# Attention units of two decoder layers: pairs of heads interleaved on TensorE and ScalarE, and rounds of a top-128 selection placed among the units

**Profiler page.** One profiled execution on the slowest core, in us unless ns is written; L12 is line 12 of the kernel. 1 busy time (PEld: TensorE's weight loads), 2 busy tenths in 40 slices (PEclk: granted clock), 3 DMA queues, 4 the chain that ended last, 5 costly groups with the idle time before them and its releaser, 6 DMA issues.

```text
span 3876.7 us, 84760 instructions
## 1 busy us (share of the span) xinstructions
PE 3660.2 (94%) x35674; PEld 2289.7 (59%) x35674; DVE 1584.5 (41%) x3424; ACT 791.5 (20%) x1801; POOL 726.9 (19%) x621
## 2 busy tenths in 40 slices
PE   5999999999989889899999999999999999999998
PEld 4544444445547777774443434455888844558887
DVE  1421211226466666662221223742535337425454
ACT  2210000011035655552000011152000011610000
POOL 3200000000024444430000000001444300023433
PEclk8999999999999999999999999999999999999999
DMA  9279999983210000003799991101222211012221
GB/s 373 109 285 357 348 364 361 345 338 121 86 64 18 17 14 18 17 14 152 312 428 428 429 424 65 56 33 44 87 87 87 88 52 65 23 44 87 87 87 44
DMA packets 56341, 626.20 MB, mean 162 GB/s; under 512 B 5904, under 2 KB 9232, under 8 KB 20496
## 3 DMA queue, kind: packets, MB, share of 16 engines
q1 hardware_dynamic: 49664, 599.41, 39.1%
q0 software_dynamic: 3968, 14.16, 1.3%
q10 hardware_dynamic: 2448, 8.91, 0.6%
HBM read 604.37 MB, written 18.09 MB: 161 GB/s over the span
## 4 chain that ended last, share of the span: by engine, by line
PE 83%; DVE 6%; issue 4%; DMA 3%; ACT 2%; DVEq 1%; ACTq 1%; SPq 0%; PEld 0%; PEldq 0%
PE bank L944 67%; PE bank L1438 11%; DMA work<-slabs 2%; DMA ring<-slabs 1%; PE bank L972 1%; PE bank L1820 1%; PE bank L1833 1%; PE bank L1493 1%; DVE hx L2590 1%; ACTq L2470 1%; ACT work L2469 1%; DVE work L2566 0%; DVE resc L2813 0%; DVE work L2575 0%; DVE work L2935 0%
## 5 line engine op out<-in xcount | busy, mean ns | idle before, releaser
L944 PE MATMUL bank<-ring,work 128*32 128x256 f32 (+3 forms) x7002 | 763.1, 437 | 62.7 <-DMA ring<-slabs 54.4
L944 PE MATMUL bank<-work 128*128 128x256 f32 (+7 forms) x3478 | 675.7, 418 | 12.3 <-DVE work L3366 4.8
L944 PEld LDWEIGHTS bank<-ring,work 128*32 128x32 f32 (+2 forms) x7002 | 315.9, 123 | 485.0 <-issue 387.0
L944 PEld LDWEIGHTS bank<-work 128*128 128x128 f32 (+3 forms) x3478 | 424.2, 170 | 242.6 <-issue 182.2
L944 PE MATMUL bank<-hx,ring 128*128 128x512 f32 (+1 forms) x1344 | 483.2, 514 | 5.1 <-DVE hx L2590 2.8
L944 PE MATMUL bank<-work,ring 128*128 128x256 f32 (+1 forms) x1616 | 478.4, 454 | 6.5 <-DVE work L2876 3.4
L944 PEld LDWEIGHTS bank<-work,ring 128*128 128x128 f32 x1616 | 305.4, 190 | 173.0 <-issue 131.2
L944 PEld LDWEIGHTS bank<-hx,ring 128*128 128x128 f32 x1344 | 254.3, 191 | 221.9 <-issue 200.7
L3564 POOL TENSOR_TENSOR work<-ring 128x512 f32<-128x512 f32 (+1 forms) x44 | 69.3, 1576 | 1566.6 <-ACT work L2046 1168.8
L2566 DVE TENSOR_TENSOR work<-work,bank 128x256 f32<-128x256 f32 x240 | 91.8, 416 | 384.0 <-ACT work L2544 380.5
L1438 PE MATMUL bank<-work 64*64 64x64 f32 x9216 | 194.0, 225 | 33.2 <-issue 22.7
(11 more groups left out here) (353 smaller groups left out, 4614.3 us busy)
## 6 DMA issues: line engine op xcount, KB each, us to landing
ring<-slabs SPq DMA_DIRECT2D x228, 2048.0 KB, 9.6
work<-slabs SPq DMA_DIRECT2D x48, 2048.0 KB, 18.3
work<-kv SPq DMA_DIRECT2D x18, 384.0 KB, 3.1
kv<-work SPq DMA_DIRECT2D x2, 3072.0 KB, 15.8
kv<-work ACTq DMA_DIRECT2D x6, 512.0 KB, 17.7
resx<-xT SPq DMA_DIRECT2D x1, 2048.0 KB, 11.0
kv<-work POOLq DMA_DIRECT2D x1, 2048.0 KB, 7.1
work<-kv POOLq DMA_DIRECT2D x1, 2048.0 KB, 27.4
```

Source lines behind the costliest of these rows:

```text
L944: return pe.matmul(out, lhsT, rhs, start=(k == 0), stop=(k == n - 1))
```

**Timings so far.**

| | before |
|---|---|
| median of 3 runs (lowest to highest) | 3882.88 us (3878.56 to 3884.18) |
| profiled execution, its own time | 3878.56 us |
| its span in the profile | 3876.7 us |
| TensorE matmul busy | 3660.2 us (94%) |
| VectorE busy | 1584.5 us (41%) |
| ScalarE busy | 791.5 us (20%) |
| GpSimd busy | 726.9 us (19%) |
| granted TensorE clock, mean | 0.99 |

**Task.**

```python
top_k = min(DSA_TOPK, S // 4)            # 128, with S = 512
for l in range(DEPTH):                   # 2 layers
    h = rms_norm(x, norm1[l])
    proj = h @ w_in[l]
    ...
    o_a = causal_block_attention(q_a, k_a, v_a, scale)          # "mla"
    o_b = sliding_window_attention(q_b, k_b, v_b, sinks, scale) # "swa", window 128
    o_c = dsa_attention(q_c, k_c, v_c, qi, ki, c_w, top_k, scale)  # "dsa"
    o_d = causal_block_attention(d_q, d_k, d_v, scale, log_f_cum=cum)  # "fox"
    x = x + concatenate([o_a, o_b, o_c, o_d]) @ w_out[l]
    h2 = rms_norm(x, norm2[l])
    x = x + square(relu(h2 @ w_up[l])) @ w_down[l]

# dsa_attention, one block of 128 queries
rel = relu(einsum('bqhd,bkd->bqhk', qi_blk, k_idx))
score = where(key_pos <= qpos, einsum('bqhk,bqh->bqk', rel, w_blk), -inf)
_, idx = top_k(score, 128)
s = einsum('bqhd,bqkhd->bqhk', q_blk, k[idx]) * scale
p = softmax(where(idx <= qpos, s, -inf));  out = einsum('bqhk,bqkhd->bqhd', p, v[idx])
```

**Change tried.** The order of TensorE's steps within a unit goes from T0 T1 L'0 L'1 T2 T3 L'2 L'3 R A to T0 T1 L'0 L'1 R, the products of heads 0 and 1 with the values, T2 T3 L'2 L'3, the products of heads 2 and 3 (L' is the next unit's). ScalarE's order goes from pt0 pt1 pt2 pt3 exp'0 exp'1 rb exp'2 exp'3 to pt0 pt1 exp'0 exp'1 rb pt2 pt3 exp'2 exp'3. On VectorE, the rounds of the second query block (384 keys) are spread through the last projections; of the 16 rounds of the third block (512 keys), four come before the first unit and twelve go into units 0 to 11, one in each, between the minimum of the next unit's head 1 and that of its head 2. The last operation on the third block's ranks moves into unit 12.

```diff
--- before.py
+++ after.py
@@ -209,15 +209,15 @@
 AT_DVE += [("u", "cqi0"), ("u", "cqi1"), ("lf", 0), ("r", "cqi0"), ("u", "cki"), ("r", "cqi1"), ("lf", 1), ("r", "cki"), ("lf", 2)]
 AT_DVE += _index(1, 0) + _index(1, 1) + [("u", "akr")] + _index(2, 0) + [("u", "bk")] + _index(2, 1) + [("r", "akr"), ("nrm",)]
 AT_DVE += [("u", "bq0"), ("r", "bk")] + _index(3, 0) + [("u", "qr0"), ("u", "qr1"), ("r", "bq0"), ("u", "bq1")] + _index(3, 1)
-AT_DVE += [("r", "qr0"), ("r", "qr1"), ("r", "bq1"), ("keep", 1), ("keep", 2), ("u", "cq0"), ("u", "cq1"), ("r", "cq0")]
-AT_DVE += [("u", "ck0"), ("r", "cq1"), ("u", "ck1"), ("r", "ck0"), ("r", "ck1"), ("keep", 3)] + [("red", 0, _h) for _h in range(HEADS)]
+AT_DVE += [("r", "qr0"), ("r", "qr1"), ("r", "bq1"), ("keep", 1), ("u", "cq0"), ("u", "cq1"), ("r", "cq0")]
+AT_DVE += [("u", "ck0"), ("r", "cq1"), ("u", "ck1"), ("r", "ck0"), ("r", "ck1"), ("keep", 2)] + [("red", 0, _h) for _h in range(HEADS)]
 for _u in range(len(ATTENTION)):
     _more = _u + 1 < len(ATTENTION)
-    AT_PE += [("T", _u, 0), ("T", _u, 1)] + [("L", _u + 1, 0), ("L", _u + 1, 1)] * _more
-    AT_PE += [("T", _u, 2), ("T", _u, 3)] + [("L", _u + 1, 2), ("L", _u + 1, 3)] * _more + [("R", _u), ("A", _u)]
-    AT_ACT += [("pt", _u, _h) for _h in range(HEADS)] + [("exp", _u + 1, 0), ("exp", _u + 1, 1)] * _more + [("rb", _u)]
-    AT_ACT += [("exp", _u + 1, 2), ("exp", _u + 1, 3)] * _more
-    AT_DVE += [("rs", _u)] + [("red", _u + 1, _h) for _h in range(HEADS)] * _more + [("ev", _u)]
+    AT_PE += [("T", _u, 0), ("T", _u, 1)] + [("L", _u + 1, 0), ("L", _u + 1, 1)] * _more + [("R", _u)]
+    AT_PE += [("T", _u, 2), ("T", _u, 3)] + [("L", _u + 1, 2), ("L", _u + 1, 3)] * _more + [("A", _u)]
+    AT_ACT += [("pt", _u, 0), ("pt", _u, 1)] + [("exp", _u + 1, 0), ("exp", _u + 1, 1)] * _more + [("rb", _u)]
+    AT_ACT += [("pt", _u, 2), ("pt", _u, 3)] + [("exp", _u + 1, 2), ("exp", _u + 1, 3)] * _more
+    AT_DVE += [("rs", _u)] + [("red", _u + 1, _h) for _h in range(HEADS)] * _more + [("ev", _u)] + [("keep", 3)] * (_u == 12)
 
 
 TURNED = ["cqi0", "cqi1", "cki", "akr", "bk", "bq0", "qr0", "qr1", "bq1", "cq0", "cq1", "ck0", "ck1"]
@@ -1950,12 +1950,12 @@
                     turned(u, 1)
                     if more:
                         logits(u + 1, (0, 1))
+                    roots_spread(u)
+                    times_values(u, (0, 1))
                     turned(u, 2)
                     turned(u, 3)
                     if more:
                         logits(u + 1, (2, 3))
-                    roots_spread(u)
-                    times_values(u, (0, 1))
                     times_values(u, (2, 3)).then_inc(at_pe, ak.one("A", u))
                 assert ak.rest() == 0
 
@@ -2523,11 +2523,13 @@
                 exponentials(0, range(HEADS))
                 for u in range(len(ATTENTION)):
                     more = u + 1 < len(ATTENTION)
-                    for h in range(HEADS):
-                        weights_back(u, h)
+                    weights_back(u, 0)
+                    weights_back(u, 1)
                     if more:
                         exponentials(u + 1, (0, 1))
                     roots_back(u)
+                    weights_back(u, 2)
+                    weights_back(u, 3)
                     if more:
                         exponentials(u + 1, (2, 3))
                 assert ak.rest() == 0
@@ -3313,23 +3315,22 @@
                 joined("bq1")
                 rounds(1, 11)
                 hidden(1)
-                rounds(2, 16)
-                hidden(2)
-                rounds(3, 1)
+                rounds(2, 2)
                 taken("cq0", ("x", "cq0"))
-                rounds(3, 3)
+                rounds(2, 2)
                 taken("cq1", ("x", "cq1"))
                 joined("cq0")
-                rounds(3, 3)
+                rounds(2, 2)
                 taken("ck0", ("x", "ck0"))
                 joined("cq1")
-                rounds(3, 3)
+                rounds(2, 2)
                 taken("ck1", ("x", "ck1"))
                 joined("ck0")
-                rounds(3, 3)
+                rounds(2, 2)
                 joined("ck1")
-                rounds(3, 3)
-                hidden(3)
+                rounds(2, 6)
+                hidden(2)
+                rounds(3, 4)
                 for h in range(HEADS):
                     lowest(0, h)
                 for u in range(len(ATTENTION)):
@@ -3337,7 +3338,11 @@
                     for h in range(HEADS):
                         if u + 1 < len(ATTENTION):
                             lowest(u + 1, h)
+                        if u < 12 and h == 1:
+                            rounds(3, 1)
                     rows_out(u)
+                    if u == 12:
+                        hidden(3)
                 assert ak.rest() == 0
                 me.first_bank()
                 me.width = 7
```

**Forecast.** The prediction took TensorE as the bound engine; a gain of 2.5 us and a loss of 2.5 us a layer, over two layers, summed to about 0 us: 3882 us, between 3872 and 3892 us.

**Effect.** The edit cost 0.52% of the run time.

The changed kernel takes 3899.26 us (median of 5 runs, 3899.18 to 3911.15) against 3882.88 us before (median of 5 runs): the ratio is 1.0052, 95% interval 1.0042 to 1.0063. It is slower by 0.5%. The profiled execution took 3897.67 us, 19.1 us more than the one before.

A forecast was written before the change was run, and what follows sets the result against it.

The forecast's parts named there:

- spreading rounds over the projections buys nothing: In the projections TensorE waits 1.5 and 1.3 us and never for VectorE, so moving selection rounds there gains nothing.
- one handshake: In each layer's 16 units, TensorE's 6.8 us for copies and ScalarE's 7.3 us for transposes are the same exchange.
- putting exponentials between its halves gains 2.5 us a layer: Removes most of that waiting where ScalarE sets the pace: about 0.4 us per dsa unit, a little in mla.
- fox units gain and lose nothing: In the fox units TensorE stays almost busy, so the new order gains nothing there.
- swa units lose about 2.5 us a layer: Four swa units lose about 0.6 us each: ScalarE waits about 0.5 us, and exponential 2 comes 0.1 to 0.2 us later.
- the 12 rounds of 1.6 us find room on VectorE: In the units VectorE waits 30.3 us for logits, 16.7 ahead of the first; the moved rounds take 19 us.
- The strongest way to slower: Rounds delay the third exponential in twelve units by some 0.7 us, 8.4 us a layer: 3900 us; slower overall: chance 0.20.

**Why the prediction was wrong.**

The measured time is 3899.3 us where no change was forecast (3882 us, 3872 to 3892 us), a ratio of 1.0052 (1.0042 to 1.0063).

**The main cause** is the new order of the steps on TensorE and ScalarE, not the selection rounds. With that order alone the kernel took 3900.8 us, ratio 1.0048 (1.0031 to 1.0065), the whole loss. On ScalarE it puts two exponentials and the spread copy ahead of the copies of heads 2 and 3. The products of heads 2 and 3 wait at TensorE for these late copies. TensorE's steps have a fixed order, so the transposes and logits of heads 0 and 1 behind them start late, their minima come late, and ScalarE waits for them with its next exponential. In the first layer's units ScalarE waited 15.0 us for minima in the changed kernel against 2.2 us before, and TensorE's products 13.9 us for copies against nothing. ScalarE's order alone, with TensorE and VectorE untouched, gave the same two waits (14.0 and 14.9 us) and a ratio of 1.0056 (1.0039 to 1.0073); with only one exponential ahead of the copies instead of two it was 1.0004 (0.9994 to 1.0014).

That the order is the cause, and that ScalarE's part of it suffices, is shown by these runs. The chain through the minima is read from the timeline and is not the whole account: with ScalarE's new order and the logits made earlier and the spread later on TensorE, ScalarE's wait for minima fell to 3.1 us, and the kernel still took 3899.1 us. What the loss consists of is TensorE's time: in the first layer's units it was idle for 17.1 us in place of 9.5, and busy for 2.4 us more (83.9 against 81.5 us). Why it was busy longer was not followed.

**That spreading rounds over the projections buys nothing: right.** TensorE did not wait for VectorE there before or after.

**That TensorE's wait for copies and ScalarE's for transposes (6.8 and 7.3 us a layer) are one handshake, and that putting exponentials between its halves gains 2.5 us a layer: the step that failed.** Right as far as it went: ScalarE's wait for transposes fell from 7.3 to 2.1 us and TensorE's 6.8 us ahead of transposes vanished. The prediction booked that as a gain in the dsa and mla units and did not ask what comes to wait for the copies once they are made later. The old order had an answer to that: by the time of the products all four copies were long made, and spread and products ran while ScalarE made exponentials. From one unit's reciprocals to the next's, the dsa units of the first layer went from 20.9 to 23.4 us and the mla units from 17.3 to 19.4 us: together 4.6 us more in place of 2.5 us less. Behind the last unit's reciprocals another 1.1 us came, which was not in the sum.

**That fox units gain and lose nothing because TensorE is nearly busy: wrong.** They went from 21.5 to 24.2 us in the first layer. TensorE was idle for 0.5 us in them before and for 1.9 us after (between the spreads of the last swa and the last fox unit), and busy for 21.1 and 22.3 us. So about half of the 2.7 us is new waiting, most of it of products for late copies, which an almost busy engine has no idle time to absorb; the rest is the longer busy time, whose cause stays open.

**That swa units lose about 2.5 us a layer: right in size,** 23.1 to 25.1 us. The prediction gave each unit a wait of 0.5 us ahead of the first exponential and 0.1 to 0.2 us ahead of the third; in two swa units of the changed kernel they were 1.06 and 0.48 us, and 0.24 and 0.24 us. But the reason was only partly the one given: TensorE's products wait for late copies in these units too (1.07 us ahead of the first of the two), and the order alone gave 25.2 us, the rounds alone 24.3 us, and the two do not add. (The 0.66 us that the prediction gives for copies 2 and 3 were read from the row of copies 0 and 1; theirs, at 2580.06 us, is as long.)

**That the 12 rounds of 1.6 us find room on VectorE: nearly right.** With the rounds moved alone the kernel took 3888.4 us, ratio 1.0014 (1.0004 to 1.0024), about 5 us. In the changed kernel even that does not show: with and without the rounds the new order takes about the same (3899.3 and 3900.8 us).

**The strongest way to slower** named 3900 us and so met the time, but by luck, as it gave another reason: rounds that delay the third exponential in twelve units. The last units, which hold no round, lost as well: from the reciprocals of the last unit but one to those of the last it took 6.07 us before and 7.08 us after.

**What stays open.** TensorE's new order alone is worse still: ratio 1.0088 (1.0071 to 1.0105), with ScalarE waiting 23.2 us for transposes that stand behind the spread and products 0 and 1. So TensorE's half alone costs more than the two together and ScalarE's half alone about as much as the two (1.0056 and 1.0048, with overlapping intervals), and a share for each cannot be given. Three other orders of TensorE's steps beside ScalarE's new one (products 0 and 1 last; logits 0 and 1 a unit early; the latter with spread and products 0 and 1 behind logits 2 and 3) gave 3895.1, 3895.9 and 3899.1 us: each shortened the wait it aimed at in some units and met another. In the kernel heads 0 and 2 share one PSUM bank for their transposes and heads 1 and 3 another, so the transposes of the next unit also need the banks that copies 2 and 3 empty; this was not varied, so how much of the loss would stay with more banks is not known. The Trainium skill, in "Perfetto Trace Analysis", section "Optimization Strategy", advises to find the gaps on the engine that one optimizes, to see which wait ends them, and to make those dependencies start sooner or end faster. The trace agrees as far as finding goes: a gap of 1.17 us on TensorE, ahead of its products, led to the late copies. But a dependency made to start sooner can make another start later: in the changed kernel TensorE's products wait 13.9 us for copies.

**What to carry to other kernels.**

A wait between two engines that is closed by putting other work between its two halves moves the second half back; before booking the gain, follow what waits for that second half, and what stands behind that waiter in its engine's fixed order. Where three engines hand a unit's work round in a ring, the period cannot be shorter than the longest closed loop (6.75 us of a period of 7.08 us here), so add up the loops of the new order, from one end of a step to its next end, not only the idle times of the old one. Steps whose result is needed last (here the products) are, as these runs suggest, best where their inputs are long made, and a small dose of the move (here one exponential in place of two) tells cheaply on which side of the loop's slack one is.

**What the runs showed that was not expected.**

Part of each layer's units is granted a lower clock, and where it falls changes from run to run and layer to layer: the same period took 4.42 us at a mean granted clock of 1.00 and 5.73 us at 0.70. It is no part of the loss in the first layer: over its units the mean was 0.98 before and after the change.

Neither half of the change is better alone than the two together: ScalarE's order alone gave 1.0056 and TensorE's 1.0088, both together 1.0048. The rounds, 19 us of VectorE's work moved into each layer's units, cost about 5 us beside the old order and nothing that can be measured beside the new one (3899.3 us with them, 3900.8 us without).
